# Memory V computed in four column blocks between the attention steps, a bias table with 32 shifted rows, and a reordered second block, in a fused two-block transformer kernel

**Profiler page.** The page is one execution under the profiler, slowest core; times in us unless marked ns, Lnnn a source line. Parts: engine busy times, 40 slices in busy tenths (PEclk is TensorE's granted clock), DMA queues, the critical chain, the costliest instruction groups (busy, mean ns, idle before and its releaser), DMA issues.

```text
span 1541.3 us, 20937 instructions
## 1 busy us (share of the span) xinstructions
PE 1477.3 (96%) x8967; PEld 811.6 (53%) x8967; DVE 468.6 (30%) x696; ACT 385.1 (25%) x531; POOL 95.0 (6%) x78
## 2 busy tenths in 40 slices
PE   8999898999999999999999999999998989899997
PEld 8897774333333333333333333333325978888776
DVE  5474443111111112112112111112113466843365
ACT  5653532111111111111111111111104354411034
POOL 1310000000000000000000000000000031451000
PEclk9999999999999999999999999999998989999999
DMA  9546657999999999999999999999995534221332
GB/s 352 164 137 141 221 211 308 411 426 428 428 428 428 429 429 429 429 429 429 429 428 429 428 429 428 429 428 427 428 427 201 174 110 145 92 84 57 111 111 107
DMA packets 49200, 483.85 MB, mean 314 GB/s; under 512 B 5073, under 2 KB 6609, under 8 KB 23377
## 3 DMA queue, kind: packets, MB, share of 16 engines
q1 hardware_dynamic: 46256, 474.76, 75.3%
q0 software_dynamic: 1840, 6.05, 2.0%
q10 hardware_dynamic: 1040, 2.10, 0.4%
HBM read 479.74 MB, written 3.15 MB: 313 GB/s over the span
## 4 chain that ended last, share of the span: by engine, by line
PE 78%; DMA 13%; DVE 4%; ACT 3%; issue 1%; POOL 0%; SPq 0%; ACTq 0%; DVEq 0%; POOLq 0%
PE PS L917 23%; PE PS L936 12%; DMA ring<-in_w_expert_in_dram 11%; PE PS L649 4%; PE PS L650 4%; PE PS L651 4%; PE PS L908 3%; PE PS L893 3%; PE PS L943 3%; PE PS L1216 3%; PE PS L655 2%; DMA ring<-in_w_mem_q_dram 2%; PE PS L657 2%; PE PS L656 2%; PE PS L1175 2%; PE PS L901 1%
## 5 line engine op out<-in xcount | busy, mean ns | idle before, releaser
L917 PE MATMUL PS<-ring,big 128*64 128x512 f32 x1536 | 338.0, 594 | 5.8 <-DMA ring<-in_w_expert_in_dram 5.8
L2075 DVE TENSOR_SCALAR big<-PS 128x512 f32<-128x512 f32 x32 | 22.1, 692 | 701.9 <-PE PS L917 701.9
L917 PEld LDWEIGHTS PS<-ring,big 128*64 128x64 f32 x1536 | 107.5, 137 | 233.3 <-issue 218.8
L936 PE MATMUL PS<-ring,big 128*64 128x512 f32 x768 | 170.1, 595 | 0.0
L1575 ACT ACTIVATE big<-big 128x512 f32<-128x512 f32 x32 | 20.1, 630 | 480.1 <-DVE big L2075 480.1
L917 PE MATMUL PS<-big 128*64 128x512 f32 x512 | 113.5, 594 | 2.1 <-DMA big<-in_w_expert_in_dram 2.1
L649 PE MATMUL PS<-uT_high,w_high 128*128 128x256 f32 x352 | 105.7, 300 | 10.2 <-POOL w_rest L1803 5.4
L936 PEld LDWEIGHTS PS<-ring,big 128*64 128x64 f32 x768 | 53.9, 137 | 98.8 <-issue 97.3
L1424 ACT ACTIVATE w_high<-ring 128x1024 fp32r<-128x1024 f32 x65 | 68.6, 1058 | 137.6 <-PE PS L651 110.8
L650 PE MATMUL PS<-uT_rest,w_high 128*128 128x256 f32 x352 | 102.0, 290 | 0.0
L651 PE MATMUL PS<-uT_high,w_rest 128*128 128x256 f32 x352 | 101.2, 287 | 0.0
(11 more groups left out here) (420 smaller groups left out, 2031.4 us busy)
## 6 DMA issues: line engine op xcount, KB each, us to landing
ring<-in_w_expert_in_dram SPq DMA_DIRECT2D x96, 2048.0 KB, 23.8
ring<-in_w_expert_out_dram SPq DMA_DIRECT2D x48, 2048.0 KB, 26.8
big<-in_w_expert_in_dram SPq DMA_DIRECT2D x32, 2048.0 KB, 23.9
ring<-in_w_in_dram SPq DMA_DIRECT2D x32, 1024.0 KB, 5.0
big<-in_w_expert_out_dram SPq DMA_DIRECT2D x16, 2048.0 KB, 28.7
ring<-in_w_mem_kv_dram SPq DMA_DIRECT2D x8, 1024.0 KB, 5.3
ring<-in_w_out_dram SPq DMA_DIRECT2D x8, 1024.0 KB, 5.0
ring<-in_w_mem_q_dram SPq DMA_DIRECT2D x4, 1024.0 KB, 26.5
```

The source lines that it names most:

```text
L917: t = mm(PS[CAP * c:CAP * c + CAP, 2 + b, :], xT_e[:, 2 * (j % 2) + i, j // 2, :], w[:, i, D * b + 512 * c:D * b + 512 * c + 512], start=F ...
L936: t = mm(PS[CAP * c:CAP * c + CAP, 0, :], actT[:, i, n, :], w[:, i, 512 * c:512 * c + 512], start=n + i == 0, stop=n + i == 4)
```

**Starting point.**

| what | value |
|---|---|
| median of three runs | 1544.21 us |
| the profiled execution, its own time | 1543.08 us |
| its span, first to last instruction | 1541.3 us |
| PE busy | 1477.3 us, 96% of the span |
| DVE, ACT, POOL busy | 468.6, 385.1, 95.0 us |
| DMA | 483.85 MB, mean 314 GB/s |
| mean granted clock of TensorE | 0.989 |

**Computes.**

```python
# first block
x = x + concat(rmsnorm(stick_breaking(q, k, v)), rmsnorm(pool(u) @ w_pool)) @ w_out
h = rmsnorm(x, g_mem_q); m = rmsnorm(mem, g_mem_kv)
q = h @ w_mem_q;  k, v = split(m @ w_mem_kv)            # 4 heads of 256
x = x + (softmax(q @ k.T / 16) @ v) @ w_mem_o
x = x + sum_over_top4_of_32_experts(gate_e * swiglu(h2 @ w1[e] + b1[e]) @ w2[e] + b2[e])
x = rmsnorm(x, g_final)
# second block
cols = rmsnorm(x, g_pre) @ w_in_2     # q k v z of A | r k v z wd ad of the time mix | gate_a gate_b
mixed = cols + (previous_token(cols) - cols) * mu        # only the time mix columns
decay = exp(-exp(-softplus(-(w0 + tanh(wd) @ w_up)) - 0.5));  a = sigmoid(a0 + ad @ a_up)
y_a = attention(q, k, v, rel_bias);  y_b = time_mix(r, decay, k, v, kk, a)
out = x + rmsnorm((sig(gate_a) * (y_a @ p_a) + sig(gate_b) * (y_b @ p_b)) @ w_out_2) ...
```

**Change tried.** Four things change together.

1. **V of the memory by columns.** The four V chunks of 256 rows by 1024 columns become four of 1024 rows by 256 columns (`v_columns`), each complete in itself (`v_unit`: 48 products of 256 columns in place of 24 of 512). Blocks 0 and 1 stay where V was; block 2 stands after OUT, around the transposes of the norm, and block 3 between the scores and the transposes of the probabilities. Blocks 2 and 3 have a third buffer pair, so they don't wait for their turn. Four `stay_busy` calls go. MQ writes banks 0 to 3. The residual of the first token half no longer waits for all of OUT.
2. **The bias table** has 32 shifted rows per head; it is read with 8 DMAs of 32 partitions in place of 2.
3. **b1** lies on 64 partitions (gate half on 0 to 31, up half on 32 to 63), so `up_bias` uses two row groups; `e_sel` is made in two instructions. The constants that b1 overwrote don't have to be loaded again.
4. **The second block.** The r and k units run first, then v and z; the mixing of r and k, and the low-rank products, run beside v and z. GpSimd's seven products go to DVE, one between two remainders at a time, and the scan is in two halves. The first remainder of GA goes from GpSimd to DVE. DVE splits the transposed activations before unit 1's remainder. `stay_busy(0, 18)` after the experts becomes 8 ahead of the overflow branch and 17 behind it.

```diff
-        PRE = [rows_of(w, k, 2) for w in (w_in[:, 0:1024], w_in[:, 1024:], w_kv[:, 0:D], w_kv[:, D:], a["w_out"][0],
-                                          a["w_mem_q"][0], a["w_mem_o"][0]) for k in (0, 2, 4, 6)]
+        def v_columns(c):
+            return w_kv[:, D + 256 * c:D + 256 * c + 256].rearrange("(k p) n -> p k n", p=128)
+
+        PRE = (by_rows(w_in[:, 0:1024]) + by_rows(w_in[:, 1024:]) + by_rows(w_kv[:, 0:D]) + [v_columns(0), v_columns(1)]
+               + by_rows(a["w_out"][0]) + [v_columns(2)] + by_rows(a["w_mem_q"][0]) + [v_columns(3)]
+               + by_rows(a["w_mem_o"][0]))
+        C_QK, C_VU, C_K, C_V, C_OUT, C_V2, C_MQ, C_V3, C_MO = 0, 4, 8, 12, 14, 18, 19, 23, 24
...
-            return bass.AP(bias_dram.tensor, start, [[512, 128], [128 * 513, HEADS], [1, 128]])
+            return bass.AP(bias_dram.tensor, start, [[512, SHIFTS], [SHIFTS * 513, HEADS], [1, 128]])
+        SHIFTS = 32
...
+            def v_unit(n, bank, lo, hi):
+
+                wH, wL = pre_chunk(n)
+                for k in range(lo, hi):
+                    for h in range(TH):
+                        ts = slice(128 * h, 128 * h + 128)
+                        t = split_rows(wH[:, k], wL[:, k], slice(0, 256), memT[0][:, k, ts], memT[1][:, k, ts],
+                                       PS[:, bank, 256 * h:256 * h + 256], k == 0 and h == 0, k == KT - 1 and h == 1)
...
-            dense_rows(C_V, 0, 1, 1, memT)
+            v_unit(C_V, 4, 0, KT)
...
-            dense_rows(C_V, 1, 3, 1, memT)
-            dense_rows(C_V, 3, 4, 1, memT)
+            v_unit(C_V + 1, 5, 0, KT)
...
-            stay_busy(0, 14)
-            transpose_halves(HN, 0, s_norm_rows, 7)
-            stay_busy(7, 2)
-            dense_T(C_MQ, 0, 4, 3, hT)
+            v_unit(C_V2, 0, 0, 6)
+            transpose_half(HN, 4, s_norm_rows, 7, 0)
+            v_unit(C_V2, 0, 6, KT)
+            transpose_half(HN, 4, s_norm_rows, 7, 1)
+            pe.wait_ge(s_qkv_evac, 7)
+            dense_T(C_MQ, 0, 4, 3, hT, 0)
...
+            v_unit(C_V3, 6, 0, 5)
+            turn_probs(0, 4)
+            v_unit(C_V3, 6, 5, 6)
+            turn_probs(1, 0)
+            v_unit(C_V3, 6, 6, KT)
...
-                        mm(PS[CAP * c:CAP * c + CAP, 2 + b, :], e_sel[0:N_EXP, :],
-                           b1_all[:, D * b + 512 * c:D * b + 512 * c + 512], start=True, stop=False)
+                        es = slice(N_EXP * b, N_EXP * b + N_EXP)
+                        mm(PS[CAP * c:CAP * c + CAP, 2 + b, :], e_sel[es, :], b1_all[es, 512 * c:512 * c + 512],
+                           start=True, stop=False)
...
+            stay_busy(0, 8)
...
-            stay_busy(0, 18)
+            stay_busy(0, 17)
...
             for k in range(KT):
...
+                unit_T(U_RW + k, k, 0).then_inc(s_ring_used, 1)
+            pe.wait_ge(s_lora_evac, 1)
             for k in range(KT):
-                unit_T(U_QK + k, k, 4).then_inc(s_ring_used, 1)
+                unit_T(U_RW + 8 + k, k, 4).then_inc(s_ring_used, 1)
+                if k == 4:
+                    pe.wait_ge(s_tanh_ready, 1)
+                    pe.wait_ge(s_rw_mix, 4)
...
             pe.wait_ge(s_wl_sig, 8)
-            pe.wait_ge(s_kk_sq, 1)
...
+            for k in range(KT):
+                unit_T(U_QK + k, k, 0).then_inc(s_ring_used, 1)
...
-            pool.wait_ge(s_w_rest, NPRE + U_GA)
-            gate_rest(U_GA, U_GB + 1)
+            pool.wait_ge(s_w_rest, NPRE + U_GA + 1)
+            gate_rest(U_GA + 1, U_GB + 1)
...
-            split_units(0, 2)
+            split_units(0, 1)
             split_T(5, uTH, uTL, "g_pre_2")
-            split_units(2, 3)
+            split_units(1, 3)
```

More of the change, by code:

```diff
@@ L718, in dense_rows @@
                 for n in range(lo, hi):
[L719 removed]
+                    early = n == 0
                     if early:
@@ L1092, in _ @@
             for k in range(KT):
-                for half in range(2):
-                    if k == 0 and half == 1:
-                        unit_T(U_RW + 1, 0, 4, range(6))
-                        pe.wait_ge(s_lora_evac, 1)
-                        unit_T(U_RW + 1, 0, 4, range(6, KT)).then_inc(s_ring_used, 1)
-                    else:
-                        unit_T(U_RW + 2 * k + half, k, 4 * half).then_inc(s_ring_used, 1)
-            pe.wait_ge(s_tanh_ready, 1)
-            pe.wait_ge(s_rw_mix, 1)
@@ new lines, in _, with head_sums @@
+            pe.wait_ge(s_wl_sig, 8)
+            for k in range(KT):
+                unit_T(U_QK + k, k, 0).then_inc(s_ring_used, 1)
+            def head_sums():
+                pe.wait_ge(s_qkv_evac, 10)
+                pe.wait_ge(s_kk_sq, 1)
+                for b in range(2):
+                    t = mm(PS[:, b, :], C("head_ones"), kk_sq[:, 512 * b:512 * b + 512], start=True, stop=True)
+                t.then_inc(s_head_sums, 1)
+                pe.wait_ge(s_bon_in, 1)
+                for b in range(2):
+                    t = mm(PS[:, 2 + b, :], C("head_ones"), bon_in[:, 512 * b:512 * b + 512], start=True, stop=True)
+                t.then_inc(s_head_sums, 1)
@@ L1655, in _, with keep_rows @@
-            for j in range(4):
-                fn(tk(sg, S)[:, j, :], banks(0, 2, S)[:, j, :], ACT.Sigmoid, bias=P("w0_2", j)).then_inc(s_wl_sig, 1)
-            for j in range(4):
-                fn(tk(rate, S)[:, j, :], banks(2, 2, S)[:, j, :], ACT.Sigmoid, bias=P("a0_2", j)).then_inc(s_wl_sig, 1)
-            split_units(19, 22)
+            split_units(3, 11)
+            def keep_rows(lo, hi):
+                for j in range(lo, hi):
+                    t = fn(rwT[:, j, :], banks(0, 8, S)[:, j, :], ACT.Copy, scale=mu_keep[:, j:j + 1])
+                    if j % 2 == 1:
+                        t.then_inc(s_rw_kept, 1)
@@ new lines, in low_rank_sig @@
+            def low_rank_sig(dst, bank, bias):
+                for j in range(4):
+                    fn(tk(dst, S)[:, j, :], banks(bank, 2, S)[:, j, :], ACT.Sigmoid, bias=P(bias, j)).then_inc(s_wl_sig, 1)
+            act.wait_ge(s_ring_used, MOE_END + USED_RK)
+            act.wait_ge(s_params_cols, 2)
+            keep_rows(0, 4)
+            split_unit(11)
+            keep_rows(4, 8)
+            split_units(12, 16)
+            warm(ACT.Sigmoid)
+            split_unit(16)
+            act.wait_ge(s_wl_done, 1)
@@ L1661, in _ @@
+            low_rank_sig(sg, 0, "w0_2")
+            split_unit(17)
+            low_rank_sig(rate, 2, "a0_2")
+            split_unit(18)
+            act.wait_ge(s_ring_used, MOE_END + USED_RW)
+            keep_rows(8, 12)
+            split_unit(19)
+            keep_rows(12, 16)
+            split_units(20, 23)
+            warm(ACT.Exp)
+            split_unit(23)
             act.wait_ge(s_wkv_cum, 1)
             fn(dec, cum, ACT.Exp, scale=-DECAY).then_inc(s_wkv_exp, 1)
+            split_unit(24)
@@ L1793, in _ @@
             for b in range(2):
-                pool.dma_start(bias[:, :, b, :], bias_view(255 - 128 * b)).then_inc(s_bias_read, 16)
+                for p in range(0, 128, SHIFTS):
+                    pool.dma_start(bias[p:p + SHIFTS, :, b, :], bias_view(255 - 128 * b - p)).then_inc(s_bias_read, 16)
             tt = nc.gpsimd.tensor_tensor
```

318 lines of the change are left out of this document (173 added, 145 removed).

**Predicted.** Loads at 428 GB/s bound the experts; PE savings count only before the first pair is given back. Dense -12.5, b1 -0.9, second block -20.7 sum to -34.1: 1543.08 gives 1509.0, on the median 1510; range 1498 to 1526.

**Outcome.** The edit saved 1.8% of the run time.

The changed kernel takes 1516.66 us in the median (1516.24 to 1517.47, 4 runs) against 1544.24 (1543.01 to 1545.86): 27.6 us faster, ratio 0.9821 with a 95% interval of 0.9804 to 0.9838. The forecast was 1510, the range 1498 to 1526. The profiled execution took 1516.81 us, 26.3 less than the one of before; its span is 1515.0.

A forecast was written before the change was run, and what follows sets the result against it.

The forecast's parts named there:

- the rivals: DVE bound from RW to VZ, 0.22; dense gain lost at stream's start, 0.08; PE-bound experts, 0.03; slower two-row-group product, 0.03.
- OUT starts earlier: Ahead of OUT: two V chunks leave, -11.1 us; the block that stays adds +0.2, ACT's rounding +0.65.
- OUT to MQ: The 9.34 us gap after OUT would hold V block 2, transposes and a short wait, 8.2 to 8.4: -1.1 us.
- MQ to scores, and softmax: Memory attention: -1.1 us between MQ and scores; softmax covers V block 3, leaving -0.1.
- bias product, once: b1's product on two row groups saves 0.9 us at the first expert only (bounds 0 and -1.4).
- first expert to last: Across the experts, PE savings after the first pair is given back are lost to the loads: 0.
- experts' end to low-rank unit: Dummies ahead of the branch remove part of 1.94 us of issue, one product fewer follows: -0.7 (bounds -0.7 and +2).
- low-rank unit to RW: Splitting transposed activations first removes PE's 2.58 us wait and part of the half-speed stretch: -3.6 (-2 to -5).
- RW to the end of QK: Second block: -5.5 us between RW and QK, and -8.1 from QK's 8 units running at RW's pace.
- VZ: In the v and z units, DVE remainders come back to about 1.2 us each, as in QK: -0.8 us.
- GA: DVE makes GA's first remainder, ending a 4.64 us wait; most turns into waiting for DVE's attention work: -3 (0 to -7).
- slips: Second block: +1.0 us allowed for new slips between two DVE pieces.

The follow-up runs named there:

- e4_b1_alone: The kernel before with b1 on 64 partitions and nothing else; 1543.7 us beside 1545.1, ratio 0.999.
- e7_turn_x_3: The changed kernel without the first 8 dummies, with the four transposes L952 made three times per expert in place of once; 1512.6 us against 1510.8 without.
- e5_table_32: The kernel before with 32 shifted rows in the bias table and nothing else; 1542.8 us beside 1545.2, ratio 0.9985.
- e3_table_128: The changed kernel with 128 shifted rows in the bias table again, nothing else; 1531.3 us, ratio 0.9913.
- e10_three_on_gpsimd: The changed kernel without the first 8 dummies, with the last three of the seven wide products given back to GpSimd; 1510.7 us.
- e1_no_8: The changed kernel without the 8 dummy products ahead of the overflow branch; 1510.8 us, ratio 0.9774.
- e2_second_5: The changed kernel with 5 dummy products in place of 17 behind the branch, the 8 ahead of it kept; 1512.9 us.
- e8_ga1_on_dve: The changed kernel without the first 8 dummies, with gate unit GA+1's remainder given from GpSimd to DVE; 1513.7 us.
- e9_ga2_before_exp: The changed kernel without the first 8 dummies, with ACT rounding gate unit GA+2 ahead of its second row of exponentials; 1509.2 us, ratio 0.9771.
- e11_out_order: The changed kernel without the first 8 dummies, with the transposed activations ahead of OUT split before chunk 15, as before the change; 1511.0 us.
- e12_filled: e9_ga2_before_exp plus the order ahead of OUT of the kernel before and 3 dummies in each of three gaps ahead of the first expert; 1511.5 us, ratio 0.9787.

**Why the prediction held, and where it was off.**

The change makes the kernel faster, as forecast, and 1516.66 lies just inside the band of 1503 to 1517 given for the forecast; but the gain is 27.6 us where 34.1 were added up, and what took the difference is in none of the rivals. By its own steps, in us, measured between the two profiled executions (whose spans differ by 26.3):

| step | predicted | measured |
|---|---|---|
| OUT starts earlier | -10.25 | -9.1 |
| OUT to MQ | -1.1 | -1.3 |
| MQ to scores, and softmax | -1.2 | -1.1 |
| bias product, once | -0.9 | -0.8 |
| first expert to last | 0 | +1.1 |
| experts' end to low-rank unit | -0.7 | **+4.8** |
| low-rank unit to RW | -3.6 | -4.4 |
| RW to the end of QK | -13.6 | -14.1 |
| VZ | -0.8 | 0.0 |
| GA | -3.0 | -1.3 |
| slips | +1.0 | in the rows above |
| sum | -34.1 | -26.2 |

**What was right.** The bound of the experts: shown by `e4_b1_alone` and `e7_turn_x_3`. From the issue of the first pair that waited for PE to the start of the last down product there are 914.6 us in the kernel before and 913.7 to 915.7 in every other kernel profiled, whether that issue falls at 243.4 or at 260.3. The two issues, before and after (the last down products, at 1171.83 and 1160.61, are shown above):

```profile
257.24 3.76 SPq L527 DMA_DIRECT2D ring<-in_w_expert_in_dram  x2
```

```profile
244.91 3.76 SPq L553 DMA_DIRECT2D ring<-in_w_expert_in_dram  x2
```

Gains ahead of it move the end one for one. The dense part is right within a few tenths but for OUT's start, 1.2 short. There the two V blocks that stay took 5.9 each, 0.7 more than two chunks of V before, where I had added 0.2 for one; ACT's rounding cost 0.9 in place of 0.65; and V began 0.3 later. The bias write as the cause of mem_q's wait is shown by `e5_table_32` and `e3_table_128`. To give it no term of its own was right for the sum, but the text doesn't say how much hangs on it: with 128 rows 14.7 of the 27.6 us are gone.

RW to QK is right in size. Of the 8.1 us in QK, 4.3 were two waits for DVE's remainders (1.41 at 1262.94, 2.89 at 1268.91) and the other 3.8 products at a lower clock (0.50 up to 1250, 0.81 from 1250 to 1255, 0.76 from 1270 to 1275); the wait of 2.89 stands behind the 6.45 us of the earlier trace rows. All of it is gone, with the clock at 1.00 from 1240 to 1280. Of the causes that I named, `e10_three_on_gpsimd` weighs one down: beside remainders that come one by one, GpSimd's products cost 1.0 us. That they hurt in the earlier trace rows because two remainders stood in a row there is my reading; no run tests it, and none separates the order from the clock.

**The step that failed** is "the dummies ahead of the branch remove part of the 1.94 us of issue [...] -0.7 (bounds -0.7 and +2)": 4.8 us the other way, outside its bounds, and 5.5 of the 7.8 us that the sum is off. I took the dummies for a matter of clock and issue and not for a piece of the path. I counted one dummy call fewer behind the branch, but not when the last one ends against when the rows are ready. Before, the two fell together (dummies until 1181.5, rows at 1181.6), so any issue time or dummy added ahead delays the transposes fully. `e1_no_8` and `e2_second_5` show it: fewer dummies, ahead or behind, bring the transposes back to when the rows are ready. Of the 4.8 us, 2.9 are dummies (50 products in place of 36) and 1.9 idle issue behind the branch (3.83 in place of 1.94).

**Two sizes.** For GA I expected DVE's chain to take what GpSimd's first remainder gave back. Instead the wait moved to GpSimd's next remainders behind ACT's exponentials (`e8_ga1_on_dve`, `e9_ga2_before_exp`). The experts' +1.1 fits the stretch at the lower clock, at 0.65 from 258 to 262: from the first issue to the last down product the variants of the changed kernel take 913.7 to 913.9 us where the clock stays at 1.00 behind the issue (`e2_second_5`, `e10_three_on_gpsimd`, `e11_out_order`), and 915.3 to 915.7 where it falls there (the changed kernel, `e1_no_8`, `e3_table_128`, `e8_ga1_on_dve`, `e9_ga2_before_exp`, `e12_filled`); the kernel before, at 1.00 too, took 914.6. VZ gained nothing: its waits for remainders, 0.20 and 0.58 us before, are 0.19 and 0.60 after.

**What to carry to other kernels.**

Ask of a stream bound by DMA at which moment the engine gives back its first buffer: work saved before it counts in full, work saved after it nothing, as long as the loads stay the slower stream. Dummy products that keep an engine busy are timed against the data they wait for; whenever something ahead of them is moved, compare the end of the last one with the end of the producer, since no wait in a profile points to them. A transfer that is harmless where it stands may be the bound of the next version: price a part of a joint change against the other parts, too, and not only against the kernel before.

**What was not expected of the hardware.**

The granted clock falls near the first expert in 13 of the 14 profiles, for about 3 to 10 us, at different times: 0.50 from 238 to 246 in `e11_out_order`, 0.50 from 250 to 254 in `e4_b1_alone`, 0.65 from 258 to 262 in the changed kernel. It stays at 1.00 there only in the kernel before; that may be why its profiled execution (1543.08) was about 2 us faster than the median of the later sessions (1545.1). PE's gaps ahead of the first expert don't explain all of it: with them filled (`e12_filled`) it fell as well, to 0.94 and 0.63 from 254 to 262, while PE was busy throughout. The idle issue behind the branch differs between kernels that have the same code there: without the 8 dummies 1.81 us (`e7_turn_x_3`) to 4.36 us (`e12_filled`), with them 3.83 us (the changed kernel) to 5.80 us (`e3_table_128`); what sets it stays open.
